# One expert's whole matrix as a unit of streamed weights, and slots released four at a time

**Trace summary.** How to read it: one execution, slowest core, us unless ns; L and a number is a source line. 1 busy time by engine, 2 the same in 40 slices (tenths; PEclk the granted TensorE clock), 3 DMA queues, 4 the chain that set the end, 5 groups by cost and what they waited for, 6 DMA issues and landing times. The chain is left out here.

```text
span 1796.7 us, 19002 instructions
## 1 busy us (share of the span) xinstructions
PE 1415.0 (79%) x7768; PEld 814.6 (45%) x7768; DVE 398.5 (22%) x915; ACT 237.4 (13%) x449; POOL 75.8 (4%) x47
## 2 busy tenths in 40 slices
PE   6999989997766766677589999899877767776764
PEld 5578964754321332233174789547433312331331
DVE  1355641212110111011023546312211110110011
ACT  1221210110100110011112312102001100110011
POOL 0002400000000000000000123000000000000000
PEclk9999999997888887888889999999888878877886
DMA  8921105353999999999966120155359999999995
GB/s 224 309 95 48 48 1 207 143 210 124 409 410 410 410 410 410 410 409 410 395 175 234 68 95 1 48 187 189 139 223 409 409 410 410 410 409 409 410 410 236
DMA packets 169390, 483.84 MB, mean 269 GB/s; under 512 B 36592, under 2 KB 36720, under 8 KB 168944
## 3 DMA queue, kind: packets, MB, share of 16 engines
q1 hardware_dynamic: 169328, 483.00, 69.9%
HBM read 481.94 MB, written 1.05 MB: 269 GB/s over the span
## 5 line engine op out<-in xcount | busy, mean ns | idle before, releaser
L756 PE MATMUL bank<-ring,m 128*32 128x512 f32 x2048 | 272.5, 679 | 118.0 <-DMA ring<-in_w_up 118.0
L768 PE MATMUL bank<-ring,m 128*32 128x512 f32 x1024 | 178.7, 836 | 111.2 <-DMA ring<-in_w_down 99.7
L756 PEld LDWEIGHTS bank<-ring,m 128*32 128x32 f32 x2048 | 64.1, 118 | 304.5 <-DMA ring<-in_w_up 174.6
L742 PE MATMUL bank<-m,xn 128*128 128x128 f32 x512 | 126.6, 423 | 43.4 <-DVE m L1185 43.4
L742 PEld LDWEIGHTS bank<-m,xn 128*128 128x128 f32 x512 | 123.5, 335 | 55.3 <-DVE m L1185 55.3
L768 PEld LDWEIGHTS bank<-ring,m 128*32 128x32 f32 x1024 | 33.2, 135 | 235.5 <-DMA ring<-in_w_down 161.0
L355 PE MATMUL bank<-xnT,ring 128*128 128x256 f32 x576 | 131.8, 392 | 5.3 <-DVE xnT L834 2.8
L355 PEld LDWEIGHTS bank<-xnT,ring 128*128 128x128 f32 x576 | 113.5, 198 | 24.1 <-DMA ring<-in_w_in 3.0
L1197 DVE TENSOR_TENSOR x<-x,bank 128x512 f32<-128x512 f32 x64 | 44.0, 688 | 343.6 <-PE bank L779 343.6
L364 PE MATMUL bank<-ring 128*128 128x512 f32 x256 | 113.7, 604 | 0.0
L1192 DVE TENSOR_TENSOR m<-m,bank 128x512 f32<-128x512 f32 x16 | 11.0, 688 | 383.6 <-PE bank L756 383.6
(11 more groups left out here) (283 smaller groups left out, 1254.8 us busy)
## 6 DMA issues: line engine op xcount, KB each, us to landing
ring<-in_w_up SPq DMA_DIRECT2D x64, 2048.0 KB, 23.8
ring<-in_w_gate SPq DMA_DIRECT2D x64, 2048.0 KB, 23.7
ring<-in_w_down SPq DMA_DIRECT2D x64, 2048.0 KB, 23.9
ring<-in_w_in SPq DMA_DIRECT2D x12, 2048.0 KB, 15.7
ring<-in_mem_w_k SPq DMA_DIRECT2D x4, 2048.0 KB, 8.6
ring<-in_mem_w_v SPq DMA_DIRECT2D x4, 2048.0 KB, 7.7
ring<-in_w_out SPq DMA_DIRECT2D x4, 2048.0 KB, 7.8
ring<-in_mem_w_q SPq DMA_DIRECT2D x4, 2048.0 KB, 7.8
```

What stands on the lines that cost most here:

```text
L742: mm = pe.matmul(bank[g][:, q * P:(q + 1) * P], xn_by_row[:, t, 4 * g + q, :], sel[:, t, :], start=t == 0, stop=t == TT - 1)
L756: mm = pe.matmul(bank[3 + part][e * SLOTS:(e + 1) * SLOTS, :], xg[:, ch, e * SLOTS:(e + 1) * SLOTS], w[:, e, q * DE:(q + 1) * DE], start=c ...
L768: mm = pe.matmul(bank[6 + n][e * SLOTS:(e + 1) * SLOTS, :], hidT[:, c4, e * SLOTS:(e + 1) * SLOTS], w[:, e, n * 512:(n + 1) * 512], start= ...
```

**Starting point.**

| what | value |
|---|---|
| median of 3 runs | 1790.78 us |
| profiled execution, span | 1796.7 us |
| TensorE matmul busy | 1415.0 us (79%) |
| TensorE weight load busy | 814.6 us (45%) |
| VectorE busy | 398.5 us (22%) |
| ScalarE busy | 237.4 us (13%) |
| GpSimd busy | 75.8 us (4%) |
| hardware queue, packets and data | 169328 packets, 483.00 MB |
| data rate over the span, mean | 269 GB/s |

**Task.**

```python
for l in range(DEPTH):                       # DEPTH = 2
    x = x + mixers(rmsnorm(x)) @ w_out[l]    # four mixers, shortened here
    x = x + memory_cross_attention(...)
    x = x + hierarchical_moe(rmsnorm(x, ffn_norm_g[l]), ...)

def expert_block(args):                      # inside hierarchical_moe
    tok, wt, e = args                        # rows of expert e, top 2 of 8 in the top group
    xb = hf[tok]                             # w_gate, w_up: 32 x 1024 x 512; w_down: 32 x 512 x 1024
    y = (jax.nn.silu(xb @ w_gate[e]) * (xb @ w_up[e])) @ w_down[e]
    return y * wt[:, None].astype(y.dtype)
```

**Change tried.** A unit becomes the whole matrix of one expert: 16 KB per partition in one run. As the contraction now needs all four experts' units for its first chunk, TensorE waits for four units ahead of each of the three products. The order of the products in the sums is as before. units_free now counts three times in a pass: after the first chunk of the up product (the four gate slots), after the first group of the down product (the four up slots), and at the end of the down product (the four down slots). The conditions under which SyncE fills a slot follow: four units wait for the same count. The helper for the layers with more than 32 tokens to an expert and the two units loaded ahead for the next layer have their counts changed in the same way.

```diff
                     def unit(n):
                         at = 12 * odd + n
                         pe.wait_ge(expert_in[at % ESLOT], 16 * (at // ESLOT + 1) + 16 * (24 // ESLOT) * pairs)
-                        return ring[:, at % ESLOT, :].rearrange("p (e k) -> p e k", e=QUAD)
+                        return ring[:, at % ESLOT, :]
...
                     for part in range(2):
-                        for n in range(4):
-                            if part == 0 and n % 2 == 0:
-                                pe.wait_ge(xg_ready[n // 2], it)
-                            w = unit(4 * part + n)
-                            for q in range(2):
-                                ch = 2 * n + q
-                                for e in range(QUAD):
-                                    mm = pe.matmul(bank[3 + part][e * SLOTS:(e + 1) * SLOTS, :], xg[:, ch, e * SLOTS:(e + 1) * SLOTS],
-                                                   w[:, e, q * DE:(q + 1) * DE], start=ch == 0, stop=ch == DC - 1)
-                            mm.then_inc((gate_full, up_full)[part] if n == 3 else units_free, 1)
+                        w = [unit(4 * part + e) for e in range(QUAD)]
+                        for ch in range(DC):
+                            if part == 0 and ch % 4 == 0:
+                                pe.wait_ge(xg_ready[ch // 4], it)
+                            for e in range(QUAD):
+                                mm = pe.matmul(bank[3 + part][e * SLOTS:(e + 1) * SLOTS, :], xg[:, ch, e * SLOTS:(e + 1) * SLOTS],
+                                               w[e][:, ch * DE:(ch + 1) * DE], start=ch == 0, stop=ch == DC - 1)
+                            if ch == DC - 1:
+                                mm.then_inc((gate_full, up_full)[part], 1)
+                            elif part == 1 and ch == 0:
+                                mm.then_inc(units_free, 1)
...
                     pe.wait_ge(hidT_ready, it)
+                    w = [unit(8 + e) for e in range(QUAD)]
                     for c4 in range(4):
-                        w = unit(8 + c4)
                         for n in range(2):
                             for e in range(QUAD):
+                                at = c4 * 1024 + n * 512
                                 mm = pe.matmul(bank[6 + n][e * SLOTS:(e + 1) * SLOTS, :], hidT[:, c4, e * SLOTS:(e + 1) * SLOTS],
-                                               w[:, e, n * 512:(n + 1) * 512], start=c4 == 0, stop=c4 == 3)
+                                               w[e][:, at:at + 512], start=c4 == 0, stop=c4 == 3)
                             if c4 == 3:
                                 mm.then_inc(y_full[n], 1)
-                            elif n == 1:
+                            elif n == 0 and c4 == 0:
                                 mm.then_inc(units_free, 1)
                     pe.drain().then_inc(units_free, 1)
...
                 def expert_unit(at, first):
                     n = at % 12
                     name, k = (("w_gate", n), ("w_up", n - 4), ("w_down", n - 8))[n // 4]
-                    rows_of = a[name].rearrange("l e (p c) f -> (l e) p (c f)", p=P)[bass.ds(first, QUAD)]
-                    sp.dma_start(ring[:, at % ESLOT, :].rearrange("p (e k) -> p e k", e=QUAD),
-                                 rows_of[:, :, 1024 * k:1024 * (k + 1)].rearrange("e p k -> p e k")).then_inc(expert_in[at % ESLOT], 16)
-
-
-                RELEASE = tuple(10 * odd + n for odd in range(2) for n in (1, 2, 3, 4, 4, 5, 6, 7, 7, 8, 9, 10))
+                    rows_of = a[name].rearrange("l e (p c) f -> (l e) p (c f)", p=P)[bass.ds(first + k, 1)]
+                    sp.dma_start(ring[:, at % ESLOT, :], rows_of.rearrange("e p k -> p (e k)")).then_inc(expert_in[at % ESLOT], 16)
+
+
+                PER_PASS = 3
+                RELEASE = tuple(PER_PASS * odd + n for odd in range(2) for n in (1, 1, 1, 1, 2, 2, 2, 2, 3, 3, 3, 3))
```

More of the change, by code:

```diff
@@ L1531, in _ @@
                 with sp.Fori(0, PAIRS - 1) as pair:
-                    units(pair, ESLOT, 24, 20 * pair)
-                    units(pair + 1, 0, ESLOT, 20 * pair)
-                units(PAIRS - 1, ESLOT, 24, 20 * (PAIRS - 1))
+                    units(pair, ESLOT, 24, 2 * PER_PASS * pair)
+                    units(pair + 1, 0, ESLOT, 2 * PER_PASS * pair)
+                units(PAIRS - 1, ESLOT, 24, 2 * PER_PASS * (PAIRS - 1))
                 sp.wait_ge(np_ready, 2)
@@ L1542, in _ @@
                         with sp.Fori(0, PAIRS) as pair:
-                            units(pair, 0, ESLOT, 20 * (PAIRS * k + pair) + 20 * (PAIRS - 1))
-                            units(pair, ESLOT, 24, 20 * (PAIRS * k + pair) + 20 * PAIRS)
+                            units(pair, 0, ESLOT, 2 * PER_PASS * (PAIRS * k + pair) + 2 * PER_PASS * (PAIRS - 1))
+                            units(pair, ESLOT, 24, 2 * PER_PASS * (PAIRS * k + pair) + 2 * PER_PASS * PAIRS)
                 with sp.If(l < DEPTH - 1):
@@ L1548, in _ @@
                     for n in range(AHEAD):
-                        sp.wait_ge(units_free, 10 * NQ * further + (20 * (PAIRS - 1) + RELEASE[24 - ESLOT + n]))
+                        sp.wait_ge(units_free, PER_PASS * NQ * further + (2 * PER_PASS * (PAIRS - 1) + RELEASE[24 - ESLOT + n]))
                         sp.sem_inc(pass_seen, 1)
```

**After the run.** New time over old: 1.0822, so slower.

The kernel after takes 1940.32 us (median, 1940.04 to 1945.57), the kernel before 1791.89 us in the same comparison: a ratio of 1.0822, 95% interval [1.0797, 1.0847], or 147 us slower by that ratio. The profiled execution spans 1943.8 us.

A forecast was written before the change was run, and what follows sets the result against it. The prediction took the weight stream to bound the expert stages: gaps 121 us, layer starts 12 and ends 10 summed to +143 us, 1934 us; 6 us off for longer runs gave 1928 us, range 1878 to 1965.

The forecast's parts named there:

- size of a gap: Each empty queue in the expert stages: first group 1.0 us, semaphores 0.2 us, fixed part of a lone transfer 2.7 us: 3.9 us.
- number of gaps: In the expert stages, two gaps in a pass, 16 passes, less one at the end: about 31, 121 us in all.
- rate of the stream: In the expert stages, 16 KB packets may move faster than 410 GB/s; no row shows it, 6 us taken off.
- What bounds the stages: In the expert stages the weight stream sets the time: 2,048 KB per 5.1 us at 410 GB/s, 61.4 us a pass.
- Where the gaps are: Queue empty once up has landed and once down has landed, two gaps a pass; none between gate and up.
- the start term: At each layer's start the first slot is freed after 8 us instead of 1.9: 12 us for both layers.
- Start and end of the stages: First slot freed later at each layer's start, 12 us; down product done later at each end, 10 us.
- The other side: Expert stream: 16 KB runs land in 4.4 us instead of 5.1, offsetting the gaps, 1785 us; faster by over 0.3%: 0.03.

**Why the prediction was right, and where its terms were off.**

The forecast was 1928 us, 1878 to 1965; the kernel took 1940.3. The main cause is the one it gave, and the experiments show it: the queue of weight loads runs empty twice in every pass, because four ring slots are freed only after the next four units have landed. With nothing changed but the release of the slots, put at the end of their own product, the kernel took 1777.2 us instead of 1940.3, 166 us less by the ratios to before, and the stream held 428 GB/s over four passes. The wait for four units and the bursts of matmuls behind it were still there in that run, and cost next to nothing but at the ends of the stages. Three terms were missized: the size of a gap, the number of gaps and the rate of the stream. The gaps cost 45 us more than forecast (166 against 121), and the faster stream gave back 35 us more (41 against 6). That the total came within 12 us is in part luck, as these two errors nearly cancel.

- **What bounds the stages: right.** The forecast said that the stream sets the time, with units of 2 MB at 410 GB/s, one every 5.1 us and 61.4 us a pass. After, a pass takes 70.8 us (down units issued at 1469.69 and 1894.45 us, six passes apart), and TensorE's idle time before the two products grows from 229 to 419 us, while its busy time in them falls from 451 to 423.
- **Where the gaps are: right.** It put one ahead of down and one ahead of the next gate, none between gate and up. At 1608 to 1610 us and at 1634 to 1636 us the trace of the kernel after has 0 GB/s, and at 1645 to 1676 us, where gate and up of the next pass load, 430. With the gate slots alone released early, half of the loss went (85 us, 1857.6 us).
- **Size of a gap: missized, 3.9 us forecast, 5.9 us measured** (166 us over 28 gaps). The first group was taken as half of a unit's 1.92 us, 1.0 us. But TensorE has stood idle for some 10 to 16 us before it and its granted clock is 0.50, the 1.2 GHz level: the chain has 1.97 us for it, and 2.2 us with the signals. With the release moved ahead of that group alone the kernel took 1883.6 us, 2.0 us a gap less. The Trainium skill, TensorE: Matmul & The Clock Gate, section "What's actually happening", gives 1.2 GHz as the state of an idle array; the trace agrees (0.53 at 1600 to 1608 us, where TensorE does nothing, and still 0.50 at 1608 to 1614 us and at 1634 to 1638 us). The rest of the gap was taken from a lone 2 MB transfer, 7.8 us less 5.1, as 2.7 us, with 0.2 us of semaphores on top. In its place, from the issue of four units to the start of the product there are 3.5 us beyond the stream's own time (23.1 us less four times 4.90), and 3.6 us with 4 KB runs. The two parts, 2.2 and 3.5 us, make 5.7 of the 5.9.
- **Number of gaps: 31 forecast, 28 measured.** In each layer the first down units are counted in the start term and the last down units have no successor: 14 a layer (the timeline has seven issues of down units and seven of gate units to an empty queue), not about 15.5.
- **Rate of the stream: missized, 6 us taken off, 41 us measured.** The forecast had no row for faster packets and took off 6 us as a guess. Between the gaps the 16 KB runs load at 430 GB/s against 410. With 4 KB units put back under the waits and releases of after, the kernel took 1981.4 us, 41 us more. The Trainium skill, DMA: Bandwidth & Descriptors, section "Where 436 GB/s comes from", puts the ceiling of the 16 ports at 435 GB/s. Against the 410 of the profile before, an estimate from this figure of the Trainium skill leaves room for at most 6%; the measured 428 to 430 lies under the ceiling, and the trace agrees.
- **Start and end of the stages: right, 22 us forecast, 23 us measured.** In layer two the first slot comes 8.3 us after the start of the gate product instead of 2.3, and from the last wait for down to the last addition to x there are 13.6 us instead of 8.0; twice 6.0 + 5.6.

With the measured terms the sum closes: 166 + 23 - 41 = 148 us, against 147 us measured, closer than the 6 to 7 us that each of 166 and 41 leaves open. The forecast's was 121 + 22 - 6 = 137. The other side that it named, units landing in 4.4 us and a time of 1785 us, did not come: they landed in 4.9 us. (Its sum was wrong as well: 983 us of stream at 4.4 instead of 5.1 us a unit shrink by 135 us, which against the 143 us added ends near 1799 us.) A faster stream shortens nothing while the queue is empty: with 41 us of faster stream in it, the kernel still lost 147 us.

The run without the gaps also tells what the layout alone is worth here. It was 18 us faster than before (ratio 0.9898): 41 us of rate less the 23 us at the start and end.

The 3.5 us that an empty queue costs beyond the stream lie about half at its start and half at its end. The issue is at 1610.71 us, and by 1614.0 us 0.71 MB have moved (2 us at 115 GB/s and 2 us at 238), for which the full rate of 428 GB/s needs 1.65 us: an estimate of 1.6 us for the start. The other 1.9 us are at the end: from 1632 us on hardly anything flows (25 GB/s), and the product starts at 1633.81. What the two times are spent on is open.

**What to carry to other kernels.**

In a ring of streamed buffers, look at which landing each release stands behind: a release after the first use of the *next* batch ties the slots to a transfer that has still to land, and where two batches fill the ring, as here (two of four units, eight slots), the queue empties at each such point. A longer ring was not tried. Price a gap as everything between the last landing and the next byte: the work ahead of the release (at the clock of an engine that has just been idle, here a granted clock of 0.50), the signals, and the start and completion of an empty queue, here 5.9 us. And keep the layout apart from the synchronisation that comes with it: here the longer, contiguous runs were worth 41 us, and the release points that came with them cost 166 us.

**What the runs showed of the hardware.**

- Runs of 16 KB per partition, in units contiguous in memory, stream at 428 to 430 GB/s over tens of microseconds, runs of 4 KB (one out of every 16 KB) at 410 to 411, though the DMA engines show a full busy share with both (1.01 and 1.03). A full share doesn't mean that the bytes can't go faster.
- SyncE's time on an issue depends on the runs as well. In the chain before, an issue of a 4 KB-run unit behind a full queue took mostly 4.7 us; with 16 KB runs it took 0.33 to 0.38 us, also where the queue was never empty (below, a line of the timeline before, and twelve gate units of the run with the early releases: shortest, median and longest in ns). In both the stream kept its full rate.

```profile
1567.57 4.72 SPq L1499 DMA_DIRECT2D ring<-in_w_down  x1
```

```profile
L1498 SPq DMA_DIRECT2D ring<-in_w_gate x12: 332/333/333, 1566.0 to 1686.0; - x12
```
